# Differential attention: the sums of exponentials move from VectorE and TensorE to VectorE and GpSimd

### Which function is being tuned?

```python
def diff_attention_group(u_q, u_k, u_v, lam, lambda_init, subln_g, cos, sin):
    B, L, _ = u_q.shape
    q = u_q.reshape(B, L, 2 * DA_HEADS, DA_QK_DIM).transpose(0, 2, 1, 3)
    k = u_k.reshape(B, L, 2 * DA_HEADS, DA_QK_DIM).transpose(0, 2, 1, 3)
    v = u_v.reshape(B, L, DA_HEADS, DA_V_DIM).transpose(0, 2, 1, 3)
    q = apply_partial_rope(q, cos, sin) * (DA_QK_DIM ** -0.5)
    k = apply_partial_rope(k, cos, sin)
    nb = L // Q_BLOCK
    qb = jnp.moveaxis(q.reshape(B, 2 * DA_HEADS, nb, Q_BLOCK, DA_QK_DIM), 2, 0)

    def block(q_blk):
        s = jnp.einsum('bgqd,bgkd->bgqk', q_blk, k).astype(jnp.float32)
        p = jax.nn.softmax(s, axis=-1).reshape(B, DA_HEADS, 2, Q_BLOCK, L)
        a = (p[:, :, 0] - lam * p[:, :, 1]).astype(v.dtype)
        return jnp.einsum('bhqk,bhkv->bhqv', a, v)

    o = lax.map(block, qb)
    o = jnp.moveaxis(o, 0, 2).reshape(B, DA_HEADS, L, DA_V_DIM)
    o = rms_norm(o, subln_g) * (1.0 - lambda_init)
    return o.transpose(0, 2, 1, 3).reshape(B, L, DA_WIDTH)
```

### What does the change do?

VectorE makes 9 additions of 128x1024 for a group instead of 12 (key blocks 0 and 1, then 4, 5, 7, 8, 10, 11, 13, 14: ten key blocks). GpSimd makes 5 (key blocks 2 and 3, then 6, 9, 12, 15: six key blocks) into a buffer of its own. TensorE no longer sums exponentials of single key blocks with ones; it sums the two accumulators, in a new function `z_sum_pe` that runs in key block 1 of the next group. The steps of the normalisation move by about one key block. The copy of the two outputs out of PSUM is split in two halves, each with its own count on the semaphore. An exponential waits for the addition of VectorE or of GpSimd that reads its buffer. The values are stored head by head instead of token block by token block, so that GpSimd's accumulator can take the place of the values of heads that are done. GpSimd's loads of projection weights stand between its additions.

```diff
@@ -96,6 +96,8 @@
         oab_t = at("oab", 180224 + 20480, [128, 1024])
         zr_t = at("zr", 180224 + 24576, [128, 1024], F32R)
 
+        zpf_t = [at("zpf%d" % i, 65536 + 4 * o, [128, 1024]) for i, o in enumerate((12288, 0, 2048))]
+
         x0_t = at("x0", 65536 + 4 * 8192, [128, 6144])
 
         hgx_t = at("hgx", 180224, [128, 7168])
...
@@ -402,13 +404,16 @@
 
 
 
-        DZ = 13
+        DADD = (1, 4, 5, 7, 8, 10, 11, 13, 14)
+        PADD = (3, 6, 9, 12, 15)
         NP = 7
         qkT = [[Rb(b * 4096 + w * 2048, 2048) for w in range(2)] for b in range(2)]
         E3 = [Rb(8192 + i * 1024, 1024) for i in range(4)]
         wrot = [Rb(4096 + i * 1024, 1024).rearrange("p (j c) -> p j c", c=128) for i in range(4)]
         wdv = Rb(8192, 4096).rearrange("p (j c) -> p j c", c=512)
-        VTM = RB[:, 0:8192].rearrange("p (a c) -> p a c", c=512)
+        VTM = RB[:, 0:8192].rearrange("p (h a c) -> p h a c", h=4, c=128)
+        zp = [RB[:, o:o + 1024] for o in (12288, 0, 2048, 2048)]
+        zpf = [zpf_t[i][:, :] for i in (0, 1, 2, 2)]
         rot = [RB[:, 14336:16384], rotk_t[:, :]]
         ropeC, ropeS = ropeC_t[:, :], ropeS_t[:, :]
         qkw = [qkw_t[:, i * 1024:(i + 1) * 1024].rearrange("p (j c) -> p j c", c=128) for i in range(2)]
...
@@ -437,12 +444,20 @@
             pool.dma_start(out=qkw_t[:, (i % 2) * 1024:(i % 2 + 1) * 1024], in_=w_qk_d[i]).then_inc(s_qkw[i % 2], 16)
 
         def da_pool(pool):
-            for i in range(2, 8):
-                qk_w_pool(pool, i)
-            pool.wait_ge(s_ds, 192)
-            pool.dma_start(out=Rb(0, 4096), in_=w_v_d).then_inc(s_hgv, 16)
+            qk_w_pool(pool, 2)
+            qk_w_pool(pool, 3)
+            for n in range(256):
+                hh, l = divmod(n, 64)
+                if n % 16 in PADD:
+                    z_pool(pool, n)
+                if hh < 2 and l in (28, 56):
+                    qk_w_pool(pool, 2 * hh + 3 + l // 28)
+                if n == 196:
+                    pool.wait_ge(s_ds, 192)
+                    pool.dma_start(out=Rb(0, 4096), in_=w_v_d).then_inc(s_hgv, 16)
             pool.wait_ge(s_dav, 256)
-            pool.wait_ge(s_dz, 16 * (DZ - 1))
+            pool.wait_ge(s_dz, 16 * len(DADD))
+            pool.wait_ge(s_dzp, DZP0 + 16 * len(PADD))
             for n in range(3):
                 slice_pool(pool, n)
 
...
@@ -509,21 +524,22 @@
             hh = g // 4
             e = E3[n % 4]
             pe.wait_ge(s_de, n + 1)
-            if kc == 0 and g:
-                pe.wait_ge(s_dev, g)
-            if kc == DZ and g:
+            for c in range(2):
+                if kc == 0 and g:
+                    pe.wait_ge(s_dev, 2 * g - 1 + c)
+                ins = pe.matmul(ps[4 + c], VTM[:, hh, kc, :], e[:, c * 512:(c + 1) * 512], start=kc == 0, stop=kc == 15)
+            ins.then_inc(s_dav, 1)
+
+        def z_sum_pe(pe, g):
+            if g:
                 pe.wait_ge(s_dna, 4 * g)
+            pe.wait_ge(s_dz, len(DADD) * (g + 1))
             for c in range(2):
-                ins = pe.matmul(ps[4 + c], VTM[:, kc, hh * 128:(hh + 1) * 128], e[:, c * 512:(c + 1) * 512], start=kc == 0, stop=kc == 15)
-            if kc >= DZ:
-                for c in range(2):
-                    ins = pe.matmul(ps[7], (ones_lo, ones_hi)[c], e[:, c * 512:(c + 1) * 512], start=kc == DZ and c == 0, stop=False)
-            ins.then_inc(s_dav, 1)
-            if kc == 15:
-                pe.wait_ge(s_dz, (DZ - 1) * (g + 1))
-                for c in range(2):
-                    ins = pe.matmul(ps[7], (ones_lo, ones_hi)[c], zr[:, c * 512:(c + 1) * 512], start=False, stop=c == 1)
-                ins.then_inc(s_zp, 1)
+                pe.matmul(ps[7], (ones_lo, ones_hi)[c], zr[:, c * 512:(c + 1) * 512], start=c == 0, stop=False)
+            pe.wait_ge(s_dzp, DZP0 + len(PADD) * (g + 1))
+            for c in range(2):
+                ins = pe.matmul(ps[7], (ones_lo, ones_hi)[c], zp[g // 4][:, c * 512:(c + 1) * 512], start=False, stop=c == 1)
+            ins.then_inc(s_zp, 1)
 
         def zinv_pe(pe, g, c):
             if c == 0:
...
@@ -557,11 +573,15 @@
                 b, p = divmod(l, NP)
                 if hh < 3 and b < 8 and p < 6:
                     proj_pe(pe, hh + 1, b, ((0, 1), (2, 3), (4,), (5,), (6,), (7,))[p])
-                if g and kc in (4, 6):
-                    zinv_pe(pe, g - 1, (kc - 4) // 2)
-                if g and kc == 10:
+                if g and kc == 1:
+                    z_sum_pe(pe, g - 1)
+                if g and kc in (5, 7):
+                    zinv_pe(pe, g - 1, (kc - 5) // 2)
+                if g and kc == 11:
                     square_sum_pe(pe, g - 1)
-            v_pe(pe, 0, 2)
+            v_pe(pe, 0, 1)
+            z_sum_pe(pe, 15)
+            v_pe(pe, 1, 2)
             zinv_pe(pe, 15, 0)
             v_pe(pe, 2, 3)
             zinv_pe(pe, 15, 1)
...
@@ -600,16 +620,19 @@
                 if n >= 4:
                     g4, k4 = divmod(n - 4, 16)
                     act.wait_ge(s_dav, n - 3)
-                    act.wait_ge(s_dz, (DZ - 1) * g4 + min(max(k4, 1), DZ - 1))
+                    if k4 in (2, 3) or k4 in PADD:
+                        act.wait_ge(s_dzp, DZP0 + len(PADD) * g4 + sum(a < k4 for a in PADD) + 1)
+                    else:
+                        act.wait_ge(s_dz, len(DADD) * g4 + sum(a < k4 for a in DADD) + 1)
                 act.activation(E3[n % 4], psum[:, 1024 * (n % 2):1024 * (n % 2) + 1024], AF.Exp, scale=0.125).then_inc(s_de, 1)
                 b, p = divmod(l, NP)
                 if hh < 3 and 0 < b <= 8 and p == 0:
                     proj_act(act, hh + 1, b - 1)
-                if g and kc == 2:
+                if g and kc == 3:
                     zinv_act(act, g - 1)
-                if g and kc == 9:
+                if g and kc == 10:
                     square_act(act, g - 1)
-                if g and kc == 12:
+                if g and kc == 13:
                     root_act(act, g - 1)
             zinv_act(act, 15)
             v_act(act, 0)
...
@@ -633,13 +656,28 @@
         def z_dve(dve, n):
             g, kc = divmod(n, 16)
             e = E3[n % 4].bitcast(F32)
+            i = DADD.index(kc)
             dve.wait_ge(s_de, n + 1)
-            if kc > 1:
-                dve.wait_ge(s_dz, (DZ - 1) * g + kc - 1)
-            if kc == DZ - 1 and g:
+            if n > 1:
+                dve.wait_ge(s_dz, len(DADD) * g + i)
+            if kc == DADD[-1] and g:
                 dve.wait_ge(s_dss, g)
-            before = E3[(n - 1) % 4].bitcast(F32) if kc == 1 else zacc
-            dve.tensor_tensor(zr if kc == DZ - 1 else zacc, before, e, ALU.add).then_inc(s_dz, 1)
+            before = E3[(n - 1) % 4].bitcast(F32) if i == 0 else zacc
+            dve.tensor_tensor(zr if kc == DADD[-1] else zacc, before, e, ALU.add).then_inc(s_dz, 1)
+
+        def z_pool(pool, n):
+            g, kc = divmod(n, 16)
+            i = PADD.index(kc)
+            z = zpf[g // 4]
+            pool.wait_ge(s_de, n + 1)
+            if i:
+                pool.wait_ge(s_dzp, DZP0 + len(PADD) * g + i)
+            elif g:
+                pool.wait_ge(s_zp, g)
+            if i == 0 and g in (4, 8):
+                pool.wait_ge(s_dav, 16 * g)
+            before = E3[(n - 1) % 4].bitcast(F32) if i == 0 else z
+            pool.tensor_tensor(zp[g // 4] if kc == PADD[-1] else z, before, E3[n % 4].bitcast(F32), ALU.add).then_inc(s_dzp, 1)
 
         def out_dve(dve, g):
             hh, qb = divmod(g, 4)
...
@@ -650,15 +688,17 @@
             dve.wait_ge(s_dav, 16 * (g + 1))
             if g:
                 dve.wait_ge(s_dnv, 4 * g)
-            dve.tensor_copy(oab, psum[:, 2048:3072]).then_inc(s_dev, 1)
+            dve.tensor_copy(oa, ps[4]).then_inc(s_dev, 1)
+            dve.tensor_copy(ob, ps[5]).then_inc(s_dev, 1)
 
         def first_dve(dve, g):
             dve.wait_ge(s_drb, 2 * g + 1)
-            dve.wait_ge(s_dev, g + 1)
+            dve.wait_ge(s_dev, 2 * g + 1)
             dve.tensor_tensor(oa, oa, ps[7], ALU.mult).then_inc(s_dnv, 1)
 
         def second_dve(dve, g):
             dve.wait_ge(s_drb, 2 * g + 2)
+            dve.wait_ge(s_dev, 2 * g + 2)
             dve.scalar_tensor_tensor(ob, ob, cols[:, 21:22], ps[7], ALU.mult, ALU.mult).then_inc(s_dnv, 1)
             dve.wait_ge(s_dnv, 4 * g + 2)
             dve.tensor_tensor(oa, oa, ob, ALU.add).then_inc(s_dnv, 1)
...
@@ -668,13 +708,13 @@
                 g, kc = divmod(n, 16)
                 if g and kc == 0:
                     evict_dve(dve, g - 1)
-                if 1 <= kc < DZ:
+                if kc in DADD:
                     z_dve(dve, n)
-                if g and kc == 4:
+                if g and kc == 5:
                     first_dve(dve, g - 1)
-                if g and kc == 6:
+                if g and kc == 7:
                     second_dve(dve, g - 1)
-                if g and kc == 13:
+                if g and kc == 14:
```

(15 more changed lines are left out.)

### Where does the old version spend its time?

One profiled execution on the slowest core, in us unless ns is written; L12 is line 12 of the kernel. 1 busy time (PEld: TensorE's weight loads), 2 busy tenths in 40 slices (PEclk: granted clock), 3 DMA queues, 4 the chain that ended last, 5 costly groups with the idle time before them and its releaser, 6 DMA issues.

```text
span 2531.0 us, 40045 instructions; the slowest of 8 cores (2510.8 to 2531.0 us)
## 1 busy us (share of the span) xinstructions
PE 2233.3 (88%) x12336; PEld 1813.6 (72%) x12336; DVE 1336.2 (53%) x2513; ACT 926.6 (37%) x1611; POOL 479.8 (19%) x780
## 2 busy tenths in 40 slices
PE   5999999988888999997889899888888889988893
PEld 4755554467777888787877778777777778777772
DVE  5567777838885443465324344444444444444465
ACT  5478778847765444332111111110111111111155
POOL 0000000004551010001122222222222222222245
PEclk9999999999988999997889999999999999999997
DMA  8000001011102231118699999999999999999997
GB/s 247 25 25 13 13 17 38 1 40 34 35 26 104 72 122 64 50 70 279 189 332 333 333 333 332 332 328 335 332 332 334 325 332 333 325 337 334 333 321 271
DMA packets 105845, 508.10 MB, mean 201 GB/s; under 512 B 15573, under 2 KB 16618, under 8 KB 71274
## 3 DMA queue, kind: packets, MB, share of 16 engines
q0 software_dynamic: 90432, 461.78, 58.1%
q1 hardware_dynamic: 15210, 43.76, 5.4%
HBM read 484.51 MB, written 26.21 MB: 202 GB/s over the span
## 4 chain that ended last, share of the span: by engine, by line
PE 62%; DMA 16%; DVE 10%; issue 6%; ACT 4%; POOL 1%; DVEq 1%; ACTq 0%; SPq 0%; POOLq 0%
PE psum L1796 14%; DMA SR<-w_gate_up 12%; PE psum L1823 7%; PE psum L517 6%; PE psum L397 6%; PE psum L1206 5%; PE psum L504 4%; PE psum L1809 4%; DVE acc L1945 4%; PE psum L1765 3%; DMA RB<-w_gate_up 2%; PE psum L488 2%; PE psum L243 2%; PE psum L1781 1%; PE psum L852 1%
## 5 line engine op out<-in xcount | busy, mean ns | idle before, releaser
L1796 PE MATMUL psum<-RB,SR 128*128 128x256 f32 x3264 | 454.8, 295 | 61.0 <-DMA SR<-w_gate_up 59.7
L1796 PEld LDWEIGHTS psum<-RB,SR 128*128 128x128 f32 x3264 | 429.8, 200 | 93.4 <-issue 87.0
L1928 DVE TENSOR_TENSOR RB<-sgt,psum 128x256 fp32r<-128x256 f32 x256 | 107.8, 421 | 647.1 <-ACT sgt L1867 635.0
L1867 ACT ACTIVATE sgt<-psum 128x256 f32<-128x256 f32 x256 | 98.6, 385 | 870.9 <-PE psum L1796 868.5
L1945 DVE TENSOR_TENSOR acc<-acc,psum 128x512 f32<-128x512 f32 x448 | 286.5, 680 | 0.7 <-PE psum L1823 0.5
L604 ACT ACTIVATE SR<-psum 128x1024 fp32r<-128x1024 f32 x256 | 257.1, 1027 | 68.8 <-PE psum L504 60.6
L1823 PE MATMUL psum<-RB 128*128 128x512 f32 x960 | 270.5, 403 | 12.7 <-DVE RB L1935 9.9
L1734 POOL DMA_DIRECT2D SR<-w_down x204 | 109.0, 534 | 719.2 <-PE psum L1809 683.7
L397 PE MATMUL psum<-RA,SR 128*128 128x512 f32 x896 | 227.9, 403 | 3.5 <-DVEq L150 1.8
L1809 PE MATMUL psum<-SR,RB 128*128 128x512 f32 x816 | 220.3, 392 | 1.2 <-DVE RB L1928 1.2
L642 DVE TENSOR_TENSOR zacc<-zacc,SR 128x1024 f32<-128x1024 f32 x160 | 195.9, 1224 | 28.7 <-ACT SR L604 18.3
(11 more groups left out here) (322 smaller groups left out, 3371.7 us busy)
## 6 DMA issues: line engine op xcount, KB each, us to landing
SR<-w_gate_up POOLq DMA_DIRECT2D x204, 1024.0 KB
SR<-w_down POOLq DMA_DIRECT2D x204, 512.0 KB
RB<-w_gate_up POOLq DMA_DIRECT2D x52, 1024.0 KB, 15.7
RB<-w_down POOLq DMA_DIRECT2D x52, 512.0 KB, 18.7
x<-x SPq DMA_DIRECT2D x16, 512.0 KB, 7.5
SR<-w_hg POOLq DMA_DIRECT2D x16, 512.0 KB, 3.8
kvw<-w_kv POOLq DMA_DIRECT2D x16, 512.0 KB, 3.6
h<-wos SPq DMA_DIRECT2D x16, 512.0 KB, 2.6
```

Of the source, the lines that this page charges most:

```text
L1796: ins = pe.matmul(ps[4 + f % 2][:, h * 256:(h + 1) * 256], wgu_b[i][:, h, j, :], xs3[ex % 2][:, j, :], start=j == 0, stop=j == 7)
```

### How fast was the old version?

| | us |
|---|---|
| time, median of 3 runs | 2530.37 |
| the three runs | 2530.29, 2530.37, 2666.3 |
| the profiled execution: its own time | 2532.82 |
| the profiled execution: span of its slowest core | 2531.0 |
| spans of the 8 cores | 2510.8 to 2531.0 |
| of that, PE / DVE / ACT / POOL busy | 2233.3 / 1336.2 / 926.6 / 479.8 |
| window 129 to 516 us (the attention's groups), PE / DVE / ACT / POOL busy | 368.70 / 289.86 / 303.48 / 2.65 |

### Faster or slower?

Run time went up by 3.4%.

The change made the kernel slower: 2618.91 us (median of 9 runs, 2611.53 to 2723.81) against 2553.82 us of the kernel before (10 runs). The ratio is 1.0339, 95% interval 1.0325 to 1.0352, some 85 us. Both medians include executions in which some cores ran at a lower clock; the ratio leaves those out. The profiled execution has a span of 2613.4 us.

What follows compares the result with a forecast made beforehand. Attention, until now at TensorE's pace, was to be bound by mutually exclusive VectorE and GpSimd additions, 25.0 us a group. That added 5 us in twelve groups and 12 us in four: 2530 + 17 = 2547 us, range 2514 to 2580.

Steps and rivals of the forecast that it cites:

- The work removed from TensorE: Attention stage: four of eight matmuls with ones go, 0.9 us a group, 15 us in all; 15 to 20 with the copy.
- the half-size copy of the outputs: Attention stage, each group: the copy could free TensorE's accumulators 0.5 us earlier, some 5 us more gain.
- The exclusion: Attention stage: 11.9 us of GpSimd and 12.4 us of VectorE additions can't run together, 24.3 us a group.
- the 0.3 us assumed: The start of a GpSimd operation, about 0.3 us, may overlap VectorE's work, leaving 22.8 us a group.
- the term for hand-overs: Attention stage: hand-overs with only four exponential buffers add one or two us to the 22.8 us a group.
- the forecast of a group: Attention stage: 25.0 us in the first twelve groups (24.6 before), 25 us in the last four (22 before).
- The upper bound: Exclusion complete and each blocked addition holding up the exponentials: 27 us a group, 2580 us; slower by over 2% 0.09.

### Why was the prediction wrong?

The main cause of the slowdown: a VectorE operation with two SBUF operands and a GpSimd addition don't run at the same time, and the waits fall on two places of VectorE's order for which TensorE and ScalarE wait; TensorE's granted clock then falls to half and makes the matmuls behind each wait slower. The groups (16, each one head and 512 queries) were 29.7 us apart instead of 24.1. With GpSimd's additions whole and every VectorE operation of the stage reading only one SBUF operand, the kernel took 0.9946 of the time before (interval 0.9929 to 0.9963); with two operands it took 1.0339. The forecast was 2547 us, 0.7% slower than before.

- **The work removed from TensorE** (four of eight matmuls with ones) was put at 0.9 us a group, and the half-size copy of the outputs at up to 5 us more, 15 to 20 us in all. The first part was right: where no VectorE operation read two SBUF operands, the groups were 23.2 us apart instead of 24.1, 12 us in all. The second isn't seen: TensorE waited 6.0 us for the copies there and 6.9 us before the change.
- **The exclusion** was foreseen, from one GpSimd operation of a later stage that took 1.58 us instead of 0.61 beside VectorE. It is what happened, and the two overlapped less than the 0.3 us assumed: a VectorE addition of 1.22 us ended 1.08 us after the GpSimd addition that it met. VectorE's additions took up to 3.4 us, GpSimd's up to 3.5 instead of 2.37, while VectorE's operations that read PSUM and one SBUF operand kept their 0.69 and 0.74 us. The Trainium skill, page "SBUF — State Buffer", section "Who interferes with whom", says that a VectorE instruction with two SBUF inputs contends with a GpSimd instruction that reads SBUF; the trace agrees with that (3.30 us instead of 1.22 beside a GpSimd addition of 2.38).
- **The step that failed first is the term for hand-overs.** The prediction added up the busy times of both engines less some overlap, 22.8 us a group, and put one or two us on top for hand-overs between the exponential buffers; it took 25.0 us, a little more than that gives. The groups were 29.7 us apart. By busy time alone the exclusion would have cost nothing, as 22.8 us is less than the 23.2 us of a group where nothing was held up; the loss comes from where the waits fall and from what follows them. At the end of a group VectorE has two additions (key blocks 13 and 14), the output and then the copy out of PSUM that frees TensorE's accumulators. At the end of one group both additions met a GpSimd addition and took over 3 us (3.22 and 3.30; the last addition of a group took 2.27 on average), and TensorE sat for 2.8 us, in others for up to 3.3. In the middle, the sum of the two components, 0.69 us of work, waited and took 2.06 us, and ScalarE's square and the exponentials behind it waited with it.
- **The clock's cost was put at nothing, without a reason.** The prediction has no term for it. After waits of about 3 us the granted clock went to 0.50 for some 7 us at the start of a group, and it was 0.84 over all groups, 1.00 before. Matmuls put into the two waits brought it to 0.98 and the kernel from 1.0339 to 1.0195 of the time before, the groups from 29.7 to 27.8 us: 1.9 us of a group at least, since the added matmuls occupy TensorE for 4.3 us a group. The same matmuls took 59.0 us less where nothing was held up (332.69 us busy at a clock of 1.00, against 391.73), which is 3.9 us a group, an estimate of the most. So of the 4.7 us by which the forecast of a group was short, the clock is 1.9 to 3.9 us and the place of the waits the rest, 0.8 to 2.8. The runs don't divide them further.
- The upper bound took 27 us a group for complete exclusion, 2580 us, and again nothing for the clock; 2618.91 us lay outside it. That the kernel with both waits filled took 2581.84 us is no confirmation of the bound, as its groups were 27.8 us apart with the time of the added matmuls in them.

Two other explanations fell. GpSimd's long addition in a ring of four exponential buffers holds nothing up by itself (2.39 us each, with VectorE reading one SBUF operand: no wait of TensorE above 0.7 us, 2510.27 us). The later sums and normalisation hold nothing up either: with GpSimd's additions cut to 16 columns the groups were 23.3 us apart.

### What carries over to other kernels?

Before handing elementwise work from VectorE to GpSimd, count which VectorE operations of the stage read two SBUF operands: here those didn't run beside a GpSimd addition, and those with an operand in PSUM (0.74 us) or with a single one (1.22 us for 128x1024) did. Don't price the exclusion by sums of busy time but at the operations that another engine waits for: a short one of 0.75 us, the normalised output, took up to 2.9 us behind a GpSimd addition of 2.4 us. And where TensorE runs without gaps, price a new wait of 2 to 3 us with the slower matmuls behind it: they were 1.9 to 3.9 us a group here, beside 2.5 us of added time without a matmul.

### What did the runs show of the hardware beyond that?

- A reduction over an axis of length one (VectorE, 128x1024 from one SBUF buffer) took 1.22 us, just as long as the addition of two buffers, and wasn't stretched by GpSimd (1.216 us mean of 120, beside additions of 2.39 us). So it can stand in for an addition, to tell whether the second operand or GpSimd's length is what holds the kernel up.
- Freeing either half of VectorE's two-operand work brought little of the groups' window (445.6 us with none freed, 421.4 us with the additions, 433.8 us with the two short operations), while freeing both brought 348.5 us: the waits are not additive.
- 26 matmuls in each group that compute nothing made the kernel 1.4% quicker, from 1.0339 to 1.0195 of the time before.
